# Another order of the seven block products, and a later return of the lasting sums' banks

**Profile.** The page is one execution under the profiler, slowest core; times in us unless marked ns, Lnnn a source line. Parts: engine busy times, 40 slices in busy tenths (PEclk is TensorE's granted clock), DMA queues, the critical chain, the costliest instruction groups (busy, mean ns, idle before and its releaser), DMA issues.

```text
span 1836.1 us, 22790 instructions
## 1 busy us (share of the span) xinstructions
PE 1797.3 (98%) x8996; PEld 1465.0 (80%) x8996; DVE 1248.5 (68%) x2048; ACT 840.4 (46%) x1313; POOL 228.5 (12%) x172
## 2 busy tenths in 40 slices
PE   9999999999999999999999999899999999999998
PEld 7775788878887888878888888778757898888886
DVE  4997666888888677476777777886667644433438
ACT  4548453445443443555344444465566442222223
POOL 0241002111110054000222221000012000000001
PEclk9999999999999999999999999999999999999999
DMA  6221405544443121140533433133102313233221
GB/s 215 70 70 36 150 24 184 181 163 138 168 153 117 47 74 65 46 161 24 207 115 115 136 122 133 49 105 102 47 24 70 126 47 115 94 107 98 92 92 46
DMA packets 120330, 189.34 MB, mean 103 GB/s; under 512 B 7816, under 2 KB 72552, under 8 KB 117152
## 3 DMA queue, kind: packets, MB, share of 16 engines
q1 hardware_dynamic: 118688, 182.81, 30.0%
q0 software_dynamic: 1392, 4.82, 0.8%
q10 hardware_dynamic: 144, 0.26, 0.0%
HBM read 185.72 MB, written 2.16 MB: 102 GB/s over the span
## 4 chain that ended last, share of the span: by engine, by line
PE 71%; DVE 16%; DMA 6%; ACT 5%; issue 3%; DVEq 0%; SPq 0%; ACTq 0%
PE bank L746 8%; PE bank L748 8%; PE bank L747 8%; DMA raw<-in_mlp_w_up 4%; DVE wl L2212 3%; PE bank L720 3%; PE bank L722 3%; PE bank L721 3%; PE bank L970 2%; ACT wh L1482 2%; PE bank L968 2%; PE bank L969 2%; DMA raw<-in_mlp_w_down 2%; PE bank L1058 2%; DVE A L2198 2%
## 5 line engine op out<-in xcount | busy, mean ns | idle before, releaser
L2212 DVE TENSOR_TENSOR wl<-raw,wh 128x2048 fp32r<-128x2048 f32 (+2 forms) x161 | 355.2, 2209 | 214.4 <-ACT wh L1482 214.2
L1482 ACT ACTIVATE wh<-raw 128x2048 fp32r<-128x2048 f32 (+1 forms) x166 | 302.0, 1826 | 323.0 <-DMA raw<-in_mlp_w_up 107.4
L746 PE MATMUL bank<-xh,wh 128*128 128x512 f32 (+1 forms) x872 | 341.2, 391 | 0.0
L748 PE MATMUL bank<-xl,wh 128*128 128x512 f32 (+1 forms) x872 | 340.3, 390 | 0.0
L747 PE MATMUL bank<-xh,wl 128*128 128x512 f32 (+1 forms) x872 | 340.3, 390 | 0.0
L746 PEld LDWEIGHTS bank<-xh,wh 128*128 128x128 f32 (+1 forms) x872 | 164.0, 188 | 37.2 <-DVE h L2428 1.7
L748 PEld LDWEIGHTS bank<-xl,wh 128*128 128x128 f32 (+1 forms) x872 | 163.9, 188 | 34.9
L747 PEld LDWEIGHTS bank<-xh,wl 128*128 128x128 f32 (+1 forms) x872 | 164.0, 188 | 34.3
L720 PE MATMUL bank<-wh,xh 128*128 128x512 f32 (+1 forms) x352 | 138.0, 392 | 0.5 <-DVE wl L2212 0.5
L722 PE MATMUL bank<-wh,xl 128*128 128x512 f32 (+1 forms) x352 | 134.1, 381 | 0.0
L721 PE MATMUL bank<-wl,xh 128*128 128x512 f32 (+1 forms) x352 | 133.9, 380 | 0.0
(11 more groups left out here) (401 smaller groups left out, 3512.3 us busy)
## 6 DMA issues: line engine op xcount, KB each, us to landing
raw<-in_mlp_w_up SPq DMA_DIRECT2D x32, 1024.0 KB, 5.6
raw<-in_mlp_w_down SPq DMA_DIRECT2D x32, 1024.0 KB, 5.2
raw<-in_w_ada SPq DMA_DIRECT2D x24, 1024.0 KB, 5.0
raw<-in_b_w_in SPq DMA_DIRECT2D x12, 1024.0 KB, 5.2
raw<-in_w_gate SPq DMA_DIRECT2D x11, 1024.0 KB, 5.3
raw<-in_w_up SPq DMA_DIRECT2D x11, 1024.0 KB, 5.3
raw<-in_w_in SPq DMA_DIRECT2D x10, 1024.0 KB, 5.0
raw<-in_w_down SPq DMA_DIRECT2D x10, 1024.0 KB, 5.0
```

Of the source, the lines that this page charges most:

```text
L746: pe.matmul(o, H[:, k, c], xh[:, k, :], start=k == 0, stop=False)
L748: step = pe.matmul(o, H[:, k, c], xl[:, k, :], start=False, stop=k == 7)
L1482: act.activation(slots[slot_of[i]][0][:, 0:n], raw_of(i)[:, 0:n], ACT.Copy).then_inc(*s_high.up(i))
L2212: dve.tensor_tensor(L[:, 0:n], raw_of(i)[:, 0:n], H[:, 0:n].bitcast(F), ALU.subtract).then_inc(*s_low.up(i))
```

**Timings so far.**

- median of 3 runs: 1837.14 us (1834.05 to 1839.25)
- the profiled execution, its own time: 1838.28 us
- its span in the trace: 1836.1 us
- TensorE busy: 1797.3 us, 98% of the span
- VectorE, ScalarE, GpSimd busy: 1248.5, 840.4 and 228.5 us
- mean granted clock of TensorE: 0.995 of full speed

**Reference program.**

```python
def squared_relu_mlp(x, w_up, w_down):
    return jnp.square(jax.nn.relu(x @ w_up)) @ w_down

h = layer_norm(DN_ALPHA * h + squared_relu_mlp(h, mlp_w_up[i], mlp_w_down[i]), ...)
```

**Modification.** Seven edits, all about the folds of m1 and m2. The parts of a fold are counted anew: the T2 pair is part 1 and the right chunk part 2, so that both ScalarE and VectorE convert the T2 pair ahead of the right chunk; the slots stay those of before. The order of the products becomes P1, P2, P6, P5, P7, P4, P3. The banks of P4 and P5 are all dropped behind P3 of the last fold. P5's first two late additions and the low part of group 7's second chunk stand further ahead in VectorE's list. The other four late additions (`last_sums`) are taken out of `mlp` and put behind the first row of the border, in m1 behind its scale and in m2 behind its normalization. SyncE waits for two signals instead of one before it fetches into the left chunk's buffer: the low part of the T2 pair and the fourth sum. `released`, `ORDER` by MLP and `STEPS` (here the same (1, 6) as before) are new names.

```diff
-    def plan_fold(i, d):
-
-        folds["m%d" % (i + 1), d] = len(chunks)
-        plan_down(i, d)
-        for nk in (4, 2):
-            slot_of[len(chunks)] = turn.pop(0)
-            chunks.append(([], nk, 512))
+    def plan_fold(key, d, m, r0):
+
+        folds[key, d] = len(chunks)
+        for c in range(2):
+            plan(m, r0, 4, c * 512, 512)
+            slot_of[len(chunks)] = turn[0]
+            turn.append(turn.pop(0))
+            chunks.append(([], (4, 2)[c], 512))
...
             plan_up(i, n)
-            slots(2 - own, 1, own, 3)
-            plan_fold(i, n - 1)
+            slots(2 - own, own, 1, 3)
+            plan_fold("m%d" % (i + 1), n - 1, mlp_w_down[i], (n - 1) * 512)
             plan_adas(ADA[i][n][2])
...
         for first in folds.values():
-            place[first + 2], place[first + 3] = place[first], place[first + 1]
+            place[first + 1], place[first + 3] = place[first], place[first + 2]
...
             return s_step.at(("fold", kd, part)) if part else s_step.at(None)
+
+        def released(i):
+
+            kd, part = fold_of.get(i, (0, None))
+            if part == 0:
+                return [low_of(i + 1), s_step.at(("fold", kd, 3))]
+            return [low_of(i + 1 if part else i)]
...
-        FACTORS = {P1: (0, 0), P2: (0, 2), P6: (2, 0), P7: (1, 0), P5: (3, 0), P4: (2, 2), P3: (1, 2)}
-
-        ORDER = (P1, P2, P6, P4, P7, P5, P3)
+        FACTORS = {P1: (0, 0), P2: (0, 2), P6: (1, 0), P7: (2, 0), P5: (3, 0), P4: (1, 2), P3: (2, 2)}
+
+        ORDER = {"m1": (P1, P2, P6, P5, P7, P4, P3), "m2": (P1, P2, P6, P5, P7, P4, P3)}
+
+        STEPS = {"m1": (1, 6), "m2": (1, 6)}
...
                             w.wait_ge(*s_row.at((key, "Q", d, P1 if s == P6 else P6, r)))
-                        elif s not in LASTING or d == 1:
+                        elif s not in LASTING or d == STEPS[key][0]:
                             banks.take(name, s == P1 or s in LASTING)
...
                         o = bank[banks.of[name]][:, :]
-                        begun = d > 1 if s in LASTING else s in (P6, P7)
-                        ends = d == 6 if s in LASTING else True
+                        begun = d > STEPS[key][0] if s in LASTING else s in (P6, P7)
+                        ends = d == STEPS[key][1] if s in LASTING else True
                         on = s in (P6, P7)
...
                             banks.drop(sum_of(key, d, P7, r))
-                    if d == 6 and s in LASTING:
+                if d == STEPS[key][1]:
+                    for s in LASTING:
                         for r in range(2):
...
                         last_high(2)
+                        weights(q1)
                         last_high(3)
-                        weights(q1)
...
                     scale(t)
+                    if amid and t == 0:
+                        amid()
                     ada_sum()
...
                     first = folds[key, d]
-                    left, right = raw_of(first), raw_of(first + 1)
+                    left, right = raw_of(first), raw_of(first + 2)
                     L0, L1, R0, R1 = left[:, 0:1024], left[:, 1024:2048], right[:, 0:1024], right[:, 1024:2048]
                     weights(first)
-                    w.wait_ge(*landed(first + 1))
-                    dve.tensor_tensor(R0, R1, R0, ALU.subtract).then_inc(*s_step.up(("fold", (key, d), 1)))
+                    w.wait_ge(*landed(first + 2))
+                    dve.tensor_tensor(R0, R1, R0, ALU.subtract).then_inc(*s_step.up(("fold", (key, d), 2)))
                     w.wait_ge(*low_of(first))
-                    w.wait_ge(*s_step.at(("fold", (key, d), 1)))
+                    w.wait_ge(*s_step.at(("fold", (key, d), 2)))
                     dve.tensor_tensor(L0, L0, R0, ALU.add).then_inc(*s_step.up(("T2", key, d)))
                     w.wait_ge(*s_step.at(("T2", key, d)))
-                    dve.tensor_tensor(L1, L1, L0, ALU.subtract).then_inc(*s_step.up(("fold", (key, d), 2)))
-                    weights(first + 1)
-                    w.wait_ge(*low_of(first + 1))
+                    dve.tensor_tensor(L1, L1, L0, ALU.subtract).then_inc(*s_step.up(("fold", (key, d), 1)))
+                    weights(first + 2)
+                    w.wait_ge(*low_of(first + 2))
                     dve.tensor_tensor(R0, R1, L0, ALU.subtract).then_inc(*s_step.up(("fold", (key, d), 3)))
-                    weights(first + 2)
...
                         weights(q0)
+                        lasting(P5, 0, 1, False)
                         last_low(2)
                         added(d, P7)
+                        weights(q1)
+                        last_low(3)
                         for t in (2, 3):
                             corner(t, ALU.add, (key, "more", t))
-                        lasting(P5, 0, 1, False)
-                        last_low(3)
-                        weights(q1)
                         added(d, P3)
-                        lasting(P4, 2, 0, True)
-                        lasting(P5, 2, 1, True)
                     owed()
+
+                def last_sums():
+                    lasting(P4, 2, 0, True)
+                    lasting(P5, 2, 1, True)
+
+                return last_sums
...
             cross("o1", "x1", 2, residual(lambda t: (s_h[t], 16)))
-            mlp("m1", "x1", 2)
-            cross(("m1", "down", 7), "x2", 3, add_down("m1", 7))
+            last_sums = mlp("m1", "x1", 2)
+            cross(("m1", "down", 7), "x2", 3, add_down("m1", 7), last_sums)
...
             normed(0)
+            last_sums()
             ada_sum()
...
             for before, i in zip(fetched, fetched[NRAW:]):
-                w.wait_ge(*low_of(before + 2 if before in fold_of else before))
+                for read in released(before):
+                    w.wait_ge(*read)
                 fetch(i)
```

More of the change, by code:

```diff
@@ L948, in fold @@
                     assert cur.take(skip) == first + part
-                for s in ORDER:
+                for s in ORDER[key]:
                     part, k0 = FACTORS[s]
@@ L2276, in row_scale, with cross @@
                 rsqrt(ln_rs[:, t:t + 1], mv[:, t, 1:2], 1, 1.0, 1e-5, 32 + t, (x_key, "rs", t), s_row)
-            def cross(row_key, x_key, n_groups, evict):
+            def cross(row_key, x_key, n_groups, evict, amid=None):
                 cur.take(low, n_groups + 1)
@@ L2862, in normed @@
                 dve.scalar_tensor_tensor(hv, hv, ln_rs[:, t:t + 1], gb[:, D:2 * D], ALU.mult, ALU.add).then_inc(*s_row.up(("m2", "h", t)))
-            mlp("m2", "x3", 7)
+            last_sums = mlp("m2", "x3", 7)
             cur.take(low, 2)
```

**After the run.** The kernel now needs 0.72% more time.

The changed kernel takes 1850.36 us (median of 6 runs), the kernel before 1837.56 beside it: a ratio of 1.0072, 95% interval [1.0058, 1.0086]. The forecast was 1851. One of the six executions took 6315.42 us and is left out of the ratio. The profiled execution has a time of its own of 1850.33 and a span of 1848.2, against 1838.28 and 1836.1.

A forecast was written before the change was run, and what follows sets the result against it. The prediction saw m1's folds bound by a ring of waits running level with TensorE (40.83 and 40.80 us). From 1838.28, 12.0 + 4.7 - 3.2 = +13.5 gave 1851.8, less 1.1 for the median: 1851, range 1836 to 1859.

The forecast's parts named there:

- The ring: m1's folds: buffer releases, transfers, conversions and running-sum steps wait in a circle; T2 first adds 12.0 us over five turns.
- S: The start of a fold's first sum, from which the prediction counts times in us.
- The rival that the ring hides it: m1's folds: slack in a turn absorbs the added wait, ring term 0, total 1838.6 us; chance 0.14.
- TensorE should wait at P5, some 2 us a fold: m1's folds, from the second on: P5, now fourth product, waits for the low part of R1 - T2.
- P4 sixth: nothing: m1's folds: T2's slot comes free later, but its next user is converted later still, so no cost.
- m2's folds: nothing: ScalarE comes late to the T2 pair and VectorE waits for it either way, so no cost.
- m1's border: Row 1 gets P4's banks and waits for late additions behind row 0's scale: +4.7 us, bounds 3.5 to 6.1.
- m2's border: -3.2: Rows 0 and 1 get free banks, TensorE starts row 0 earlier at full clock: -3.2 us, bounds -6.1 to -1.
- The bound's mishap: m2's border: row 2's banks, freed by the same late additions, hold up TensorE; gain then only -1 us.
- The borders do not win: Denies the rival that late additions no longer hold TensorE in either border: -6.9 us, 1830; chance 0.13.
- The sum: Whole kernel: m1's folds 12.0, m1's border 4.7 and m2's border -3.2 make +13.5 us, bounds +6.4 to +18.1.
- The rival of the clock in the folds: Folds: TensorE's waits at P5 lower its clock, adding about 5 us: 1856, with four such waits 1861; chance 0.10.

The follow-up runs named there:

- run 1: Changed kernel with m1's fold conversions in the order of before (right chunk ahead of the T2 pair): 1836.5 us, ratio 0.9992.
- run 6: Changed kernel with P1's two additions ahead of the fourth sum in m1's folds: 1858.46 us, ratio 1.0109.
- run 4: Changed kernel with the old order of products, and ScalarE's and VectorE's order in the last fold as before too: 1851.10 us, ratio 1.0076.
- runs 2 and 3: Changed kernel with the old order of products in both MLPs: 1855.37 us; the same with P5's two additions back behind the corners: 1855.62 us.
- run 5: Changed kernel with m2's fold conversions in the order of before (right chunk ahead of the T2 pair): 1851.31 us, ratio 1.0070.
- run 7: Changed kernel with m1's four late additions made ahead of the border, banks still given back last: 1845.87 us, ratio 1.0044.
- run 9: Changed kernel with m1's conversions as before and m1's late additions ahead of its border: 1833.41 us; with m2's late additions ahead too: 1831.55 us.
- run 8: Changed kernel with m2's four late additions made ahead of its border, banks still given back last: 1849.19 us, ratio 1.0062.
- run 10: Second kernel of run 9, with the next weights' low parts behind row 0's and row 1's scale in m1's border: 1826.91 us, ratio 0.9944.

**Why the prediction came out as it did.**

**The ring** was right as a mechanism and nearly in size. The idle is 1.99 where 2.0 was worked out, the buffer free at S + 11.6 as worked out, the five turns +11.45 for 12.0; and taking back the conversions' order alone takes the turns back to 40.8 (run 1). Its two pieces came as worked out, too: 2.1 ahead of the release for 2.1, and 0.4 at the running sum for 0.3, in the turn shown. The rival that the ring hides it is out: the turns grew, and that run takes them back.

**"TensorE should wait at P5, some 2 us a fold" failed.** TensorE waits one or two products earlier: at P6 for P1's additions (4.5 in five waits) and at P2 for the relu (1.9 in three), which ScalarE now does behind both of the fold's large highs (502.25 to 505.9 in fold 5). The step compared P5's start with the low part it needs, and stepped over the products in front of it. P6 goes on in P1's two banks, so it needs P1's additions, and those stand on VectorE behind the fourth sum, which T2 first had made late. Run 6 shows the order: with P1's additions moved ahead, the next wait is the predicted one, at P5. For the time it made no difference as far as run 6 tells: there the waits at P6 are gone, and the time follows the ring.

**"P4 sixth: nothing"** held for the time (run 4: 1851.1 with the old order). But the step looked at T2's slot alone. P5 fourth frees R1 - T2's slot early, and ScalarE's new order in the last fold lives on that: 4 to 5 us if it is taken away (runs 2 and 3 against run 4). This edit of ScalarE's stands in the diff, but has no line in the words on the change or in the prediction.

**m2's folds: nothing** held (run 5), and by the reason given: in fold 2 of the changed kernel ScalarE still converts both in one stretch of 3.71 (from 978.33), and VectorE waits 2.55 for the first, before 2.73.

**m1's border: the place was right, the size 4.7 was short.** Row 1 starts at S + 41.9 as worked out, with some luck: 36.3 + 4.9 + 0.7, for 36.0 + 5.3 + 0.6. Then its 24 matmuls took 8.4 from first start to the next group, not the 5.44 of full clock: 3.0 of half clock, outside the bounds of 0 to 2.55. The bound was the 12 matmuls of one row of the profile at half clock; here 13 or 14 ran at it. The whole is 6.4, just beyond the 6.1 given as the worst. Two undoings show what it is made of: without T2 first in fold 6 3.5 come back (run 1), without the additions behind row 0's scale 4.1 (run 7), and without both all but 0.2 (run 9). The two overlap, so they have no fixed shares.

**m2's border: -3.2, measured -3.5**, by the way described: row 0 at once and at full clock, VectorE setting the pace. The bound's mishap, row 2 held by the same late additions, is there with 0.64. What the prediction left together, run 8 takes apart: the additions' place loses 1.5, so what is left of the change there, the banks' order as far as runs 4 and 5 exclude the rest, gains 5.0.

**The borders do not win**: row 1 of m1 waits 6.45, longer than `ada_sum` did before, and m2's -3.5 is too small beside it.

**The sum** of 13.5 met 14.4 in the profiled executions and 12.8 in the medians. Part of its closeness is luck: the ring was taken 0.5 too dear, m2's gain 0.3 too small and m1's border 1.7 too cheap, and the 0.9 that the sum was short by met 2.3 less in stretches for which it has no term.

**The rival of the clock in the folds** did not come: over the five turns the granted clock is 1.00, behind waits of up to 1.5. It lay one edit away: in run 6, TensorE waited 2.15 at P5 in the fourth turn's fold (476.20), went on at half clock, matmuls 0.43 apart instead of 0.227, and the turn's clock was 0.96. The Trainium skill ("TensorE: Matmul & The Clock Gate", section "HAM oscillation — how this bites in real kernels") tells of a wait for data that costs the array its clock; run 6 agrees in the two folds of five where the wait was 2.1, the changed kernel's folds do not show it. The prediction's words that the rows show the fall only behind the two waits of the borders were too narrow, too: the trace of the kernel before has another fall between m1 and m2, without a wait of TensorE's (0.66 over 620 to 630).

**What to carry to other kernels.**

When a reordering puts a step that needs another engine's result ahead of one that doesn't, look for the ring that the step lies in: here 2.0 us of idle in each of five turns, on an engine that is busy 68% of the span, came back as 11.5. Before a consumer's new wait is placed, go through all its work in order, the earlier pieces too, and for each moved piece ask which buffer's last reader it waits for. And a set of edits can hold gains and losses that only single undoings show: here banks given back last gained in m2's border, while the conversions' order and the additions' place lost, and the kernel without those two, with work moved out from ahead of row 0, beats both.

**What was not expected of the hardware.**

Between m1 and m2 the granted clock falls once in the stretch of 610 to 660 in ten of the thirteen profiled executions (before: 0.66 over 620 to 630, the changed kernel: 0.83 over 640 to 650), and not in those of run 7 and the two of run 9. In all ten the half clock begins at eight matmuls of 16 rows (line 1167 before, 1178 in the changed kernel) or within 1.3 us behind them, and those eight stand in the other three too. From the crossing to m2's first sum these three take 328.9 to 329.1, before 331.2, the changed kernel 330.4, run 10 331.7. So about 2 us came or went in a stretch that no edit touches, and 1.3 to 1.5 of what runs 7 and 9 gained on the changed kernel lies there. The other executions point the same way: the mean granted clock is 0.998 in 12 of the 17 of runs 7 and 9, and 0.995 to 0.996 in every one of the kernel before beside them. Why the shorter border of run 10 has the fall again is open.
